# Decoder step with float32 attention: order of two VectorE steps per attention task, order of the value products, place of the gate drain

### What does this kernel compute?

```python
for i in range(DEPTH):                       # DEPTH = 4, D_MODEL = 1024, D_FF = 2816
    x += 0.5 * post1(FFN1(pre1(x)))
    x += post2(MIX[i % 3](pre2(x)))          # 0 conv, 1 NSA, 2 differential attention
    x += 0.5 * post3(FFN2(pre3(x)))

# NSA, per query: 16 heads of 64 in 4 groups; three branches, each a softmax and a value product
p_c = masked_softmax(q @ kc * scale, mask_c);  o_c = p_c @ vc       # keys compressed by 32
p_s = masked_softmax(q @ k_s * scale, mask_s); o_s = p_s @ v_s      # selected blocks of 64
p_w = masked_softmax(q @ k_w * scale, mask_w); o_w = p_w @ v_w      # window
o = gates[..., 0:1] * o_c + gates[..., 1:2] * o_s + gates[..., 2:3] * o_w

# differential attention: 8 heads, two softmax maps each
a = p[:, :, :, 0] - lam * p[:, :, :, 1];       o = rms_norm(a @ v) * (1 - lam_init)
```

### Which lines change?

Three places are touched. In VectorE's list of the attention tasks the maximum of task n is placed ahead of the normalising of task n-1 (in the differential layer both then follow the copy of the iteration's first piece). In VectorE's list of the input projection the gate tile's drain is placed ahead of the splitting of two more weight units. In `round_values` the loop over sequences becomes the innermost one, in an order in which each product goes to another quadrant than the one before it. TensorE's and ScalarE's lists of the tasks stay as they are.

```diff
                 for n in range(len(tasks) + 2):
-                    if 1 <= n <= len(tasks):
-                        task_mix(n - 1)
                     copy_piece(n, 0)
                     if n < len(tasks):
                         task_max(n)
+                    if 1 <= n <= len(tasks):
+                        task_mix(n - 1)
                     copy_piece(n, 1)
...
                     for g in s.ins[1:]:
+                        if g.kind == "gate":
+                            drain(s, g)
                         split_to(g.end + 2)
-                        drain(s, g)
+                        if g.kind != "gate":
+                            drain(s, g)
...
-                    for b in range(DEC):
-                        for kt in range(2):
-                            for g in range(GROUPS):
+                    for kt in range(2):
+                        for g in range(GROUPS):
+                            for b in (0, 2, 4, 6, 1, 3, 5, 7):
                                 quad, j = b // 2, 4 * (b % 2) + g
                                 mm = MM(ps[32 * quad:32 * quad + 32, 5, 0:d],
                                         wide(k, kind)[:, 4 * kt + quad, 32 * j:32 * j + 32], values(b, kt, g),
```

### Where does the old version spend its time?

One profiled execution on the slowest core, in us unless ns is written; L12 is line 12 of the kernel. 1 busy time (PEld: TensorE's weight loads), 2 busy tenths in 40 slices (PEclk: granted clock), 3 DMA queues, 4 the chain that ended last, 5 costly groups with the idle time before them and its releaser, 6 DMA issues.

```text
span 2310.0 us, 42005 instructions
## 1 busy us (share of the span) xinstructions
PE 2194.0 (95%) x17523; PEld 2093.4 (91%) x17523; DVE 1453.4 (63%) x1703; ACT 942.1 (41%) x1111; POOL 149.8 (6%) x166
## 2 busy tenths in 40 slices
PE   7999999999999979899999999779999999999997
PEld 6999999999999945799999999469999999999997
DVE  5664977647655567376656646656664765687663
ACT  3443344444435325244444434324443444434442
POOL 3000110001001000010010001001000100101000
PEclk9999999999999989899999999989999999999999
DMA  6555445554554433345535554414555455454550
GB/s 209 182 177 170 146 162 188 179 197 134 182 198 142 163 113 132 113 146 182 191 126 185 181 197 150 143 53 133 188 172 182 148 181 184 149 196 147 182 192 29
DMA packets 286122, 370.78 MB, mean 161 GB/s; under 512 B 12247, under 2 KB 212360, under 8 KB 285924
## 3 DMA queue, kind: packets, MB, share of 16 engines
q1 hardware_dynamic: 282378, 364.57, 47.4%
q10 hardware_dynamic: 3610, 4.28, 0.5%
HBM read 364.87 MB, written 8.11 MB: 161 GB/s over the span
## 4 chain that ended last, share of the span: by engine, by line
PE 49%; issue 9%; DVE 4%; POOL 1%; ACT 0%; POOLq 0%; DVEq 0%; ACTq 0%
PE ps L1365 13%; PE ps L1367 13%; PE ps L1366 13%; PE ps L1674 1%; PE ps L1420 1%; PE ps L1424 1%; PE ps L1421 1%; POOL rs L609 1%; PE ps L1587 1%; DVE kt_dec L1170 1%; DVE probs L1117 1%; PE ps L1577 1%; PE ps L1544 1%; PE ps L1373 1%; PE ps L1531 0%
## 5 line engine op out<-in xcount | busy, mean ns | idle before, releaser
L855 DVE TENSOR_TENSOR w_low_ring<-wstage,w_high_ring 128x2048 fp32r<-128x2048 f32 x332 | 728.5, 2229 | 263.5 <-ACT w_high_ring L625 184.4
L1365 PE MATMUL ps<-x_hi,w_high_ring 128*128 128x264 f32 x3112 | 889.2, 286 | 1.4 <-DVE w_low_ring L855 0.8
L1367 PE MATMUL ps<-x_hi,w_low_ring 128*128 128x264 f32 x3112 | 885.4, 285 | 0.0
L1366 PE MATMUL ps<-x_lo,w_high_ring 128*128 128x264 f32 x3112 | 884.3, 284 | 0.0
L1365 PEld LDWEIGHTS ps<-x_hi,w_high_ring 128*128 128x128 f32 x3112 | 587.1, 189 | 3.1 <-issue 2.3
L1366 PEld LDWEIGHTS ps<-x_lo,w_high_ring 128*128 128x128 f32 x3112 | 588.6, 189 | 0.0
L1367 PEld LDWEIGHTS ps<-x_hi,w_low_ring 128*128 128x128 f32 x3112 | 587.5, 189 | 0.0
L1365 PE MATMUL ps<-h_hi,w_high_ring 128*128 128x264 f32 x1664 | 474.6, 285 | 4.1 <-issue 4.1
L1367 PE MATMUL ps<-h_hi,w_low_ring 128*128 128x264 f32 x1664 | 474.6, 285 | 0.0
L1366 PE MATMUL ps<-h_lo,w_high_ring 128*128 128x264 f32 x1664 | 473.5, 285 | 0.0
L625 ACT ACTIVATE w_high_ring<-wstage 128x2048 fp32r<-128x2048 f32 (+2 forms) x172 | 307.0, 1816 | 300.5 <-PE ps L1367 289.2
(11 more groups left out here) (284 smaller groups left out, 1835.3 us busy)
## 6 DMA issues: line engine op xcount, KB each, us to landing
wstage<-in_ffn_w_in_dram SPq DMA_DIRECT2D x352, 512.0 KB, 5.0
wstage<-in_ffn_w_out_dram SPq DMA_DIRECT2D x160, 512.0 KB, 4.6
wstage<-in_conv_w_in_dram SPq DMA_DIRECT2D x48, 512.0 KB, 4.8
wstage<-in_nsa_w_in_dram SPq DMA_DIRECT2D x20, 512.0 KB, 4.9
wstage<-in_ffn_w_out_dram SPq DMA_DIRECT2D x32, 256.0 KB, 3.3
wstage<-in_conv_w_out_dram SPq DMA_DIRECT2D x16, 512.0 KB, 4.5
wstage<-in_cache_nsa_dram SPq DMA_DIRECT2D x16, 512.0 KB, 4.3
wstage<-in_diff_w_in_dram SPq DMA_DIRECT2D x16, 512.0 KB, 5.1
```

Of the source, the lines that this page charges most:

```text
L855: V.tensor_tensor(w_low_ring[:, u % RING, 0:n, 0:cols], wstage[:, stage_of["w", u] % RING, 0:n, 0:cols], w_high_ring[:, u % RING, 0:n, 0:c ...
L1365: MM(out, wh, hi, start=first, stop=False)
L1366: MM(out, wh, lo, start=False, stop=False)
L1367: return MM(out, wl, hi, start=False, stop=last)
```

### How fast was the old version?

| what | value |
|---|---|
| median of 3 runs | 2312.07 us (2311.69 to 2314.15) |
| span of the profiled execution | 2310.0 us |
| PE busy | 2194.0 us (95%) |
| DVE (VectorE) busy | 1453.4 us (63%) |
| ACT (ScalarE) busy | 942.1 us (41%) |

### What was predicted before the run?

The prediction took a loop of handoffs between the in-order lists of TensorE and VectorE, neither full, to set the attention tasks' period. It summed 2312 + 24.5 (swap) - 14 (rotation) + 0 (gate drain) to about 2322 us, range 2308 to 2335.

### What happened to the run time?

Run time went up by 0.9%.

The changed kernel took 2330.86 us (median of 4 runs, 2326.89 to 2338.68) beside 2313.11 us for the kernel before: 17.75 us more, a ratio of 1.009 with a 95% interval of 1.0074 to 1.0106. The profiled execution took 2334.63 us with a span of 2332.9 us, 22.9 us over the span before.

The account below looks back on a forecast made before the run.

Parts of the forecast that it names:

- The loop: Attention tasks, maximum first: NSA period with 256 keys about 7.5 us, 2.0 more, 14 over seven iterations; differential layer 10.5 us.
- The first eight NSA tasks: NSA tasks with half the keys and more VectorE work behind: taken as even, no time added.
- the swap's term: Maximum ahead of normalising in both layers' attention tasks: lost cover costs 14 us (NSA) plus 10.5 (differential), together +24.5 us.
- The rotation: Value products of both layers: neighbours with different output columns overlap, halving some 31 us, less VectorE's lag: -14 us.
- The gate drain: Input projection: earlier drain frees TensorE's transposes but delays VectorE's splits: 0 us.
- The other side: Whole kernel about 2300 us if four quadrants overlap fully (-22) and lost cover costs only 10; chance of faster 0.12.

### Why was the prediction right in its direction and too small in its main term?

**The main cause of the 17.75 us is the swap of maximum and normalising.** Alone it costs 41.3 us (2351.52 us with only the swap, against 2310.25); the other two parts, the new order of the value products and the earlier gate drain, together give back 17.3 us (2292.96 us with only them). These add up to 24.0 us, 6.2 more than the whole change; the changed kernel's own runs spread over 11.8 us, and in the traced executions the parts add up to 2.8 us less than the whole (39.6 and -19.5 against 22.9), so no run shows that the parts act on each other. With the maximum of task n ahead, the normalising of task n-1 waits for the maximum, the maximum for TensorE's new scores, the scores for the values that stand ahead of them in TensorE's list, and the values, behind the transposes, for the previous normalising. Before, the maximum ran while TensorE did transposes and values.

**The loop was sized about rightly.** The prediction set the NSA period with 256 keys at 7.5 us instead of 5.5; with TensorE kept busy by throwaway products it measured 7.49 us in five of seven periods, 7.73 and 7.05 in the first two. For the differential layer it estimated 10.5 us in all, from 1.5 us an iteration that no row backs; with the same throwaway products, so that the granted clock stayed at 1.00 as before the change, that layer's tasks took 78.9 instead of 68.7 us, 10.2 more, and that the two agree so closely is partly luck. In the NSA tasks the same kernel shows 11.0 us more (114.9 against 103.9) where 14 were forecast. The first eight NSA tasks, taken as even, are even: from the first maximum to the eighth normalising the changed kernel took 51.96 us (825.80 to 877.76) instead of 52.08 (827.13 to 879.21).

**The step that failed is the size of the swap's term: 24.5 us forecast, 41.3 measured.** The prediction took every duration of TensorE from the trace before and so kept its clock. In the changed kernel TensorE's waits for the normalising in the differential tasks grew from 3.3 us in one iteration to 18.2 us in eight, and the granted clock of those tasks fell from 1.00 to 0.75. Since TensorE's transposes, values, pieces and scores are now links of the loop, slower ones lengthen every period: those tasks took 94.5 us. Keeping TensorE busy in its waits took them to 78.9 us and the kernel from 2330.86 to 2319.75 us, although TensorE did more. In the traced executions the swap's cost in the tasks of both layers falls from 41.5 us (15.7 + 25.8) to 21.2 (11.0 + 10.2): about half is the loop, half the clock. The medians give less for the clock, 11.1 us, or 8.3 against the kernel before of each occasion, so its share of the 41 us lies between 8 and 20 and stays open; that both cost is shown. (The NSA part is also blurred: the granted clock of those tasks was 0.89 before, 0.90 with the change and 0.94 with the throwaway products.) In the differential tasks the lower level came with the waiting and the upper one returned with work; the Trainium skill says the same on its page "TensorE: Matmul & The Clock Gate", section "What's actually happening": "the default state is throttled, and activity releases the throttle."

**The rotation, the new order of the value products, was taken about right, for another reason.** The forecast was -14 us by halving 31 us of products. The stretches that hold them shrank by 14.7 us in the changed kernel (7.9 and 6.8) and by 16.9 with the order of the tasks put back (10.8 and 6.1). But the rows give 29.2 us of products (8.4, 6.6 and 14.2), and these did not halve: at full clock the second NSA round went from 6.6 to 1.8 us. Part of that was lost: in the changed kernel the first NSA round ran at the lower level (records of 314 instead of 219 ns), and in the differential layer VectorE's normalising of the outputs ends later than the products, so the copy of their rows no longer waits at all, where it had waited 6.56 us. The Trainium skill's page "TensorEngine Tiling (Array Packing)", section "Key Properties", states that different tiles can execute weight loads and matmuls in parallel, and its section "Theoretical Speedup" gives up to 4x for a dimension of at most 32; the 3.7x here, with 32 output partitions a product, agrees.

**The gate drain was taken as nothing, and is nothing.** The forecast was 0 us for reading the gate tile out of PSUM earlier. It comes 2.7 us sooner behind the key and value drain in front of it, VectorE idles 1.65 us for it, and the first maximum follows that drain by 33.07 us instead of 33.05. The kernels with one part of the change give the same: 33.20 us with the swap alone and 33.09 with the early gate drain but the old order of the tasks. This was read from traces; the gate drain was not run alone.

**The other side** was a kernel at about 2300 us if four quadrants overlapped fully (-22 us) and the swap cost only 10 us. About four did overlap, for 14.7 to 16.9 us of the stretches; the swap cost four times as much, 41.3 us.

**That the time fell as near as it did is partly luck.** 10 us more were forecast and 17.75 measured, while the swap's term was 16.8 us too small; the two other parts gave 3.3 us more than forecast, and the 6.2 us by which the parts exceed the whole hid more of the error.

### What carries over to other kernels?

When two steps on one engine are swapped, write down for every engine in which order its list runs and follow the releasers round until they come back to the first step: the sum along that circle is the new period, and a step that runs beside it adds nothing. A stage in which TensorE begins to wait may then also run at the lower clock, so price its part of the circle at both levels. Order small products so that neighbours write to different quadrants (groups of 32 output partitions), and look at which other wait ends last before counting the whole gain.

### What did the runs show of the hardware that was not expected?

- The granted clock of the differential tasks moved from 1.00 to 0.73 by a swap on VectorE alone (0.75 with the whole change), and back to 1.00 with 6 to 14 throwaway products (1.69 us for 14) per task in TensorE's waits. In the NSA tasks with 256 keys of the changed kernel a wait of 2.1 us in every period left it at 1.00 in some periods and at 0.81 in others; why stays open.
- Four float32 products into four quadrants overlap almost fully: 14 ns from start to start with 64 columns, against 52 ns into one quadrant, while a single record lasts 219 ns in both.
